# The gate products of a gated linear recurrence, taken in plain fp32 straight from the landing buffers

**Profile.** One profiled execution on the slowest core, in us unless ns is written; L12 is line 12 of the kernel. 1 busy time (PEld: TensorE's weight loads), 2 busy tenths in 40 slices (PEclk: granted clock), 3 DMA queues, 4 the chain that ended last, 5 costly groups with the idle time before them and its releaser, 6 DMA issues.

```text
span 1798.6 us, 24315 instructions
## 1 busy us (share of the span) xinstructions
PE 1620.9 (90%) x8786; PEld 1331.9 (74%) x8786; DVE 1120.4 (62%) x1828; ACT 861.5 (48%) x1399; POOL 11.6 (1%) x36
## 2 busy tenths in 40 slices
PE   3989989899999999888659999799886899999999
PEld 1764548788888897777449999686664788978888
DVE  2346563654444456699853766686655478787785
ACT  3225445723232236677543444454323276657583
POOL 1000000000000000000000000000000000000000
PEclk9999999899999999999866999899897799999999
DMA  8277752323333322333133566452220089878882
GB/s 334 76 277 265 254 188 71 117 83 93 93 100 98 93 83 59 94 94 117 47 95 104 166 187 187 127 165 94 94 82 12 26 288 346 300 257 332 277 329 117
DMA packets 193625, 279.71 MB, mean 156 GB/s; under 512 B 12306, under 2 KB 111092, under 8 KB 187388
## 3 DMA queue, kind: packets, MB, share of 16 engines
q1 hardware_dynamic: 191888, 269.92, 45.1%
q0 software_dynamic: 1152, 8.39, 1.2%
q10 hardware_dynamic: 492, 0.18, 0.0%
HBM read 277.40 MB, written 1.05 MB: 155 GB/s over the span
## 4 chain that ended last, share of the span: by engine, by line
PE 71%; DVE 17%; ACT 6%; issue 3%; DMA 2%; ACTq 0%; SPq 0%; DVEq 0%; POOL 0%; POOLq 0%
PE bank L429 61%; DVE weights_lo L402 2%; PE bank L666 2%; ACT weights_hi L390 1%; PE bank L1239 1%; PE bank L1223 1%; DVE work L2545 1%; DMA work<-in_c_ctx_dram 1%; DVE work L2582 1%; PE bank L1207 1%; DVE turn L2573 1%; DVE work L2592 1%; DVE work L2424 1%; DVE x_and_ctx L2545 1%; DVE x_and_ctx L549 1%
## 5 line engine op out<-in xcount | busy, mean ns | idle before, releaser
L402 DVE TENSOR_TENSOR weights_lo<-stage,weights_hi 128x1024 fp32r<-128x1024 f32 x332 | 394.6, 1221 | 70.7 <-ACT weights_hi L390 67.2
L390 ACT ACTIVATE weights_hi<-stage 128x1024 fp32r<-128x1024 f32 x332 | 337.5, 1055 | 160.7 <-PE bank L429 108.3
L429 PE MATMUL bank<-act_hi,weights_hi 128*128 128x256 f32 (+2 forms) x1072 | 346.9, 324 | 28.3 <-DVE act_lo L511 18.7
L429 PE MATMUL bank<-act_lo,weights_hi 128*128 128x256 f32 (+2 forms) x1072 | 344.2, 321 | 0.0
L429 PE MATMUL bank<-act_hi,weights_lo 128*128 128x256 f32 (+2 forms) x1072 | 343.8, 321 | 0.0
L429 PEld LDWEIGHTS bank<-act_hi,weights_hi 128*128 128x128 f32 x1072 | 216.5, 202 | 45.2 <-issue 19.3
L429 PEld LDWEIGHTS bank<-act_lo,weights_hi 128*128 128x128 f32 x1072 | 216.9, 202 | 11.1
L429 PEld LDWEIGHTS bank<-act_hi,weights_lo 128*128 128x128 f32 x1072 | 216.8, 202 | 11.0
L429 PE MATMUL bank<-weights_hi,ff_hi 128*128 128x512 f32 x560 | 220.1, 393 | 1.9 <-DVE ff_lo L2758 1.9
L429 PE MATMUL bank<-weights_hi,act_hi 128*128 128x512 f32 (+1 forms) x488 | 198.1, 406 | 25.9 <-DVE act_lo L2606 17.0
L429 PE MATMUL bank<-weights_hi,ff_lo 128*128 128x512 f32 x560 | 219.6, 392 | 0.0
(11 more groups left out here) (382 smaller groups left out, 2074.1 us busy)
## 6 DMA issues: line engine op xcount, KB each, us to landing
stage<-in_mlp_w_dram SPq DMA_DIRECT2D x128, 512.0 KB, 4.1
stage<-in_w_dram SPq DMA_DIRECT2D x96, 512.0 KB, 6.0
ada_rows_in<-in_ada_w_dram SPq DMA_DIRECT2D x40, 1024.0 KB, 5.4
x_and_ctx<-in_w_dram SPq DMA_DIRECT2D x48, 512.0 KB, 5.9
work<-in_w_dram SPq DMA_DIRECT2D x48, 512.0 KB, 6.3
stage<-in_w_in_dram SPq DMA_DIRECT2D x32, 512.0 KB, 4.3
stage<-in_lru_w_in_dram SPq DMA_DIRECT2D x20, 512.0 KB, 4.7
ada_rows_in<-in_ada_w_dram POOLq DMA_DIRECT2D x8, 1024.0 KB, 13.3
```

The costliest lines, as they stand in the source:

```text
L390: act.eng.activation(whi[u % NRING][:], landing(act, u)[:], ACT.Copy).then_inc(sem("hi_ready"), 1)
L402: dve.eng.tensor_tensor(wlo[u % NRING][:], landing(dve, u)[:], whi[u % NRING][:].bitcast(F32), ALU.subtract).then_inc(sem("lo_ready"), 1)
L429: m = pe.eng.matmul(ps, l, r, start=start and j == 0, stop=stop and j == 2, skip_group_check=True)
```

**Starting point.**

| | before |
|---|---|
| time, median of 3 | 1800.21 us |
| the profiled execution | 1800.35 us |
| its span | 1798.6 us |
| TensorE busy | 1620.9 us (90%) |
| VectorE busy | 1120.4 us (62%) |
| ScalarE busy | 861.5 us (48%) |
| chain that ended last | PE 71%, DVE 17%, ACT 6%, issue 3%, DMA 2% |

**Reference program.**

```python
def rglru_coeffs(u, w_a, b_a, w_i, b_i, lam):
    ub = uf.reshape(B, T, N_LRU_BLOCKS, LRU_BLOCK_W)
    r = jax.nn.sigmoid(jnp.einsum('btnk,nkj->btnj', ub, w_a.astype(f32)).reshape(B, T, W) + b_a.astype(f32))
    i = jax.nn.sigmoid(jnp.einsum('btnk,nkj->btnj', ub, w_i.astype(f32)).reshape(B, T, W) + b_i.astype(f32))
    log_a = -LRU_C * jax.nn.softplus(-lam.astype(f32)) * r
    a = jnp.exp(log_a)
    bx = jnp.sqrt(-jnp.expm1(2 * log_a)) * (i * uf)
    return a, bx
...
    u_x = centred_dwconv(h_x @ w_rec, conv_w, conv_b)
    u_c = centred_dwconv(h_c @ w_rec, conv_w, conv_b)
...
        a_x, bx_x = rglru_coeffs(u_x, w_a[d], b_a[d], w_i[d], b_i[d], lam[d])
        ys_x, _ = linear_scan(a_x, bx_x, hc_last, rev, True)
```

**Patch.** The gate products become one plain fp32 matmul each, of the gate weights as they lie in the landing buffer with the convolved input as it is, in place of three fp32r matmuls. The ten gate units are split by neither engine, the input is not split, and a landing buffer that holds a gate unit is loaded again once TensorE has used it. A call that would have split a gate unit passes over it and still counts it.

```diff
+        def split_at(name, ln, u, per):
+
+            return ln.at(name, Affine(u + 1 - sum(j < u for j in GATE_UNITS), per))
+
+        def whole(ln, u):
+
+            return ln.i is None and u in GATE_UNITS
+
+        def emptied(ln, u, per):
+
+            return (sem(USED), u + 1) if whole(ln, u) else split_at("lo_ready", ln, u, per)
...
             elif u >= NSTAGE:
-                sp.eng.wait_ge(*sp.at("lo_ready", Affine(u - NSTAGE + 1, per)))
+                sp.eng.wait_ge(*emptied(sp, u - NSTAGE, per))
...
+                if whole(act, u):
+                    act.unit += 1
+                    continue
...
+                if whole(dve, u):
+                    dve.unit += 1
+                    continue
...
             def lru_gates(n):
-                t.wait_ge(sem("u_split"), 2 * n + 2)
+                for m in (0, 1):
+                    t.wait_ge(*pe.freed(("rec", n, m)))
                 for kind, b0 in (("a", 4), ("i", 0)):
-                    wh, wl = unit_begin(pe, (2, 2, 256))
+                    t.wait_ge(*pe.at(*landed(pe, pe.unit)))
+                    w = stage[pe.unit % NSTAGE][:].rearrange("p (a b c) -> p a b c", a=2, b=2)
+                    pe.unit += 1
                     for md in range(4):
                         m, d = md // 2, md % 2
                         if plan.uses[b0 + md]:
                             t.wait_ge(*pe.bank_free(b0 + md))
                         ps = pe.take((kind, n, md), b0 + md)
                         for k in range(2):
-                            uh, ul = fhi[:, (n % 2) * 2 + k, :], flo[:, (n % 2) * 2 + k, :]
-                            mm = three(pe, ps[:], wh[:, d, k, m * P:m * P + P], wl[:, d, k, m * P:m * P + P], uh, ul,
-                                       k == 0, k == 1, True)
+                            mm = t.matmul(ps[:], w[:, d, k, m * P:m * P + P], U[n % 2][:, k, :],
+                                          start=k == 0, stop=k == 1)
...
                     conv_taps(ps, U[n % 2][:, m, :], lambda j: params[:, 2, 10 * j + c_:10 * j + c_ + 1], 4, 2, 2,
                               ("rec", n, m))
-                    o = (n % 2) * 2 + m
-                    v.tensor_copy(fhi[:, o, :], U[n % 2][:, m, :]).then_inc(*dve.mark())
-                    v.wait_ge(*dve.own())
-                    v.tensor_tensor(flo[:, o, :], U[n % 2][:, m, :], fhi[:, o, :].bitcast(F32),
-                                    ALU.subtract).then_inc(*dve.mark("u_split"))
                 split_lo(dve, 4)
```

More of the change, by code:

```diff
@@ L351, in load_unit @@
                 if before >= 0:
-                    sp.eng.wait_ge(sem("lo_ready"), before + 1)
+                    sp.eng.wait_ge(*emptied(sp, before, 0))
             elif u >= NSTAGE:
-                sp.eng.wait_ge(*sp.at("lo_ready", Affine(u - NSTAGE + 1, per)))
+                sp.eng.wait_ge(*emptied(sp, u - NSTAGE, per))
             dims, src = unit
@@ L398, in split_lo @@
                     return
+                if whole(dve, u):
+                    dve.unit += 1
+                    continue
                 if u >= NRING:
                     dve.eng.wait_ge(*dve.at(USED, Affine(u - NRING + 1, per)))
-                dve.eng.wait_ge(*dve.at("hi_ready", Affine(u + 1, per)))
+                dve.eng.wait_ge(*split_at("hi_ready", dve, u, per))
                 dve.eng.tensor_tensor(wlo[u % NRING][:], landing(dve, u)[:],
@@ L408, in unit_begin @@
             u, per = pe.unit, unit_step(pe)
-            pe.eng.wait_ge(*pe.at("lo_ready", Affine(u + 1, per)))
+            pe.eng.wait_ge(*split_at("lo_ready", pe, u, per))
             pe.unit += 1
```

**Outcome.** The edit cost 2.9% of the run time.

The changed kernel took 1851.07 us (median of four runs, 1849.8 to 1852.91) against 1800.96 us for the kernel before on the same chip: a ratio of 1.0288, 95% interval 1.027 to 1.0307, that is 50.1 us slower. It was forecast at 1834 us, slower, between 1820 and 1846: the direction held, the size didn't.

A forecast was written before the change was run, and what follows sets the result against it. It took VectorE's chain in the recurrent mixer, 31.3 us a round, as the bound. Rounds 1 and 2 +14.8, round 0 about +8.5, round 3 +10.2 and perhaps 1 sum to +34: 1834 us, 8 in 10 between 1820 and 1846.

The forecast's parts named there:

- The main cause, foreseen: Recurrent mixer: the i-gate unit's buffer comes free only at the i product's end, so ScalarE stands at the split; +10.2 us a round.
- The terms of the sum: Convolution start to first coefficient, 12.8 us before: 4.7 + 1.7 + 4.7 + 1.1 + 1.3 + 4.9 + 4.6 = 23.0 us.
- The savings on VectorE: Recurrent mixer: input's split, about 1.1 us, and in three rounds two gate-unit remainders with issue gap, 2.8 us, leave the chain.
- it isn't the limit: Recurrent mixer: VectorE's chain sets the round, 31.3 us a block; TensorE only steps in between convolution and coefficients.
- Plain matmuls cost about what the three did: Gate products on TensorE: one plain matmul costs about as much as the three it replaces; no size given.
- perhaps 1 more: Round 3 of the recurrent mixer: output units wait for the last gates, perhaps 1 us beyond the +10.2.
- the prediction's other terms: Round 3, from product end: load 4.7, split 1.1, sigmoid's table load 1.3, sigmoids 4.9, then 4.6 us to the first coefficient.

**Why the prediction was right about the direction and short on the size.**

**The main cause, foreseen.** The changed kernel is 50 us slower because a gate unit now keeps its landing buffer until TensorE has multiplied with it. The unit behind it in that buffer is one that ScalarE must split ahead of the sigmoids, so ScalarE stands 5.9 to 6.3 us in each round at a split while finished gate products wait in PSUM. That wait alone, put into the kernel before with all its products and splits unchanged, took 1843.7 us against 1799.9 us (43.8 us slower). The changed kernel with four landing buffers for gate units alone took 1797.4 us. With the shared buffers and the loads as late as they are, but the late splits moved behind the sigmoids, it took 1814.8 us. The prediction named this wait: the last of the four units that ScalarE splits ahead of a block's sigmoids lands in the buffer of that block's i-gate unit.

The Trainium skill says in "PSUM — Partial Sum Buffer", section "Engine vs sequencer instructions", that the queues of ScalarE and VectorE are strict FIFO. The trace agrees: the eight sigmoids, the last of whose inputs was ready at 749.8 us, start at 756.1 us, behind the split and a table load.

**The terms of the sum.** The prediction made the stretch from a convolution's first tap to the first coefficient 23.0 us, for 12.8 before. With the holding alone in the kernel before it is 23.1 us. (Two differences nearly cancel there: the input's split is still in, 1.1 us, and the load is shorter, 3.8 instead of 4.7 us.) The savings on VectorE are real too: the changed kernel has 21 us less work on it.

**The step that failed: "it isn't the limit".** The prediction kept VectorE's chain as the one that sets the round, with TensorE stepping in between, and forecast rounds of 31.3 + 7.4 = 38.7 us. (Its 31.3 us was misread: convolutions started at 773.43 and 805.01 us, 31.6 us apart, and the sum is 39.0 us.) They were 43.1, 43.8 and 44.1 us (from gate product to gate product: 749.82, 792.93, 836.69, 880.83), because another loop had become the longer one. The prediction saw that the last i product waits for bank 3 and did not follow the banks the other way: TensorE's next recurrent product takes banks 2 and 3 back from the i products, after the seventh and eighth sigmoid. With the sigmoids late, TensorE can't start its recurrent and gelu products during the wait. One round of the changed kernel is then, in order: wait from the gate product's end to the seventh sigmoid's end 10.6, recurrent and gelu products 18.75, gate product 13.75, together 43.1 us. VectorE is no longer waited for: its last tap ends 6.3 us ahead of the gate product's end, 1.7 us before the change, so its own loop would have made about 38.5 us (an estimate, 43.1 less 4.6), close to what was forecast. The same kernel with those two sigmoids moved to the front had rounds of 39.6 to 40.7 us, and took 1844.8 us instead of 1851.1 us.

The three rounds added 11.5, 12.2 and 11.8 us where 7.4 each were forecast, 13.3 of the 17 us between 1834 and 1851. More than half of that is a term that the prediction did not have: TensorE's clock falls during the wait, and the recurrent and gelu products take 18.75, 19.27 and 19.56 us instead of the 16.65 us that they take with four landing buffers for gate units alone, 7.6 us together. It counts because TensorE's loop is the longest. Without it that loop would still be 41.0 us in the first round (an estimate, 43.1 less 2.1), over VectorE's.

**"Plain matmuls cost about what the three did": mis-sized.** The prediction gave no row for it. Sixteen plain products take 13.75 us, 0.86 us each; sixteen of three passes take 10.9 us (48 at 0.227 us from start to start), 0.68 us each. That is 2.9 us a round on the engine whose loop sets it. With landing buffers of their own they cost nothing in total, since TensorE's round is then 30.4 us with them, still under the 31.6 us of before. The Trainium skill, in "FP8 and Floating Point Precision", section "TensorE Precision Notes", states four passes for true fp32. The trace nearly agrees: at the full clock, 0.86 us is 3.8 times the 0.227 us of one fp32r matmul of the same shape.

**The last term, "perhaps 1 more" where output units wait for the last gates, was too small.** In the fourth round ScalarE's square roots wait for a unit of output weights whose buffer gate product 4 holds, and that product waits for the sigmoids, runs 15.39 us instead of 13.75 at the reduced clock, and is followed by a landing of 4.15 us. From the end of gate product 3 to the scan stage of block 3 it is 29.7 us, for 14.9 before: 14.8 us added, where the prediction's other terms, counted from the product's end, come to 11.3 (4.7 + 1.1 + 1.3 + 4.9 + 4.6 = 16.6, for 5.3 before). So the last term was 3.5 us.

**Why the savings did not show.** The work taken off VectorE and ScalarE lay on a chain that no longer set the round. With landing buffers of their own for the gate units they show only as far as TensorE's longer gate products let them: a round 1.2 us shorter, and a ratio to the kernel before of 0.999 whose interval reaches 1.0001.

**What to carry to other kernels.**

Before a consumer reads straight from a landing buffer, ask how much longer the buffer is held and which instruction, on which in-order engine, stands in front of the load that it delays. Here a copy that looked like waste was what set the buffer free. Write down every loop through the shared resources, each with its own length (here VectorE's, about 38 us, an estimate from the 41.9 us measured with the holding alone less 1.1 and 2.8 us of removed splits, and TensorE's through PSUM banks 2 and 3, 43.1 us): a delay that lands on one may make another the longest, and the round is the longest of them, not the old one plus the delay. Removing an operation is worth measuring apart from the buffering that comes with it: with four buffers of their own the same products cost nothing, and with shared ones 50 us.

**What the runs showed of the hardware that was not expected.**

TensorE pays for the wait a second time in its clock. Windows of the changed kernel (us; busy time and count of PE, PEld, DVE, ACT, POOL; the granted clock; DMA share, GB/s):

```profile
736.00:749.80 13.80, 13.79 (x33) 5.79 (x31) 5.83 (x6) 3.73 (x4) 0.00 (x0) 1.00 0.14 39
749.80:760.40 10.60, 0.00 (x0) 0.02 (x1) 1.92 (x2) 6.63 (x10) 0.00 (x0) 0.70 0.83 248
760.40:764.40 4.00, 3.99 (x10) 3.13 (x11) 0.00 (x0) 3.97 (x6) 0.00 (x0) 0.50 0.00 0
764.40:779.10 14.70, 14.70 (x89) 13.16 (x88) 13.18 (x20) 9.21 (x13) 0.00 (x0) 1.00 0.01 1
```

After 10.6 us without work the granted clock is 0.50, 1.2 GHz, and the first matmuls of 512 columns start 0.43 us apart (761.40, 761.83) instead of 0.23 (764.86, 765.09). The recurrent and gelu products take 18.75 us, where the kernel with four landing buffers for gate units alone, whose clock stays at 1.00 in these rounds, takes 16.65 us: 2.1 us in this round, nearly all of it the ten matmuls at the lower clock, 2.6 in the next and 2.9 in the third. The Trainium skill, in "TensorE: Matmul & The Clock Gate", section "What's actually happening", names the same two levels, 1.2 GHz when the array has been idle and 2.4 GHz when it is busy; the trace agrees with both.
